# Everything behind the gating layer's mix on own and sample tokens only, in plain fp32 on column strips of 32

## The diff under test

From the output product of the gating layer on, only 96 columns of tokens are kept as operand: 64 own and 32 for samples (8 of them filled). Weights are used raw, in fp32, without the split into two parts. A product takes the 32 tokens of a strip as the loaded operand (128x32) and streams weights past it, and writes 32 partitions of the output: four strips cover 64 own tokens times two halves of the columns, and four more carry the sample tokens with a quarter of the columns each. For a block of 128x1024 weights of the MLP that is four matmuls of 512 columns and four of 256 in place of six of 512. The residual is copied into that packed layout by 10 small DMAs of GpSimd's queue while the gating layer is still at work; row norms are summed on ScalarE and folded across strips by a small matmul. The weights of the second MLP are laid out anew on the host so that a strip reads its half contiguously. The output y leaves in four stores instead of two.

```diff
-NATIVE = (range(B_Q, B_V), range(B_OUT, B_OUT + GB), range(B_SO, B_SO + GB))
+NATIVE = (range(B_Q, B_V), range(B_OUT, B_OUT + GB), range(B_SO, BLOCKS))
+UPS = 4
...
+            for g in range(DG):
+                sp.wait_ge(y_new, g + 2)
+                sp.dma_start(o["y"][:, XW * g:XW * g + QG], x_p[:, g, 0:QG]).then_inc(stored, 16)
+            sp.wait_ge(stored, 16 * 2 * DG)
 
...
+            pool.wait_ge(w_used, used(B_SV - 1))
+            pool.memset(x_p[:, :, QG:XW], 0.0).then_inc(pad_done, 1)
+            pool.memset(g_f[:, :, OWN:OC], 0.0).then_inc(pad_done, 1)
+            pool.dma_start(fold[:, :, :], i["fold"]).then_inc(fold_in, 16)
+            pool.wait_ge(x_new, 2 * DG)
+            pool.wait_ge(pad_done, 2)
+
+            def residual(dst, src, at, width):
+                pool.dma_start(dst, src.rearrange("p (g c) -> p g c", g=DG)[:, :, at:at + width]).then_inc(packed_in, 16)
+
+            for t in range(2):
+                residual(x_p[OWN * t:OWN * t + OWN, :, 0:QG], x1[OWN:P, :], QG * t, QG)
+            for j in range(P // SW):
+                for r in range(REQ):
+                    at = SW * j + NQ * r
+                    residual(x_p[at:at + NQ, :, QG:XW], x1[GAP * r:GAP * r + NQ, :], P * j, P)
...
+            def own_products(ks, x, last, own, smp, len_own, w_own, w_smp):
+
+                def of_own():
+                    for kk, k in enumerate(ks):
+                        for n in range(P // SW):
+                            at = SW * (n % 2)
+                            pe.matmul(ps[SW * n:SW * n + SW, own, 0:len_own], x[:, k, at:at + SW], w_own(kk, n // 2),
+                                      start=(k == 0), stop=(k == last), skip_group_check=True)
+
+                def of_samples():
+                    for kk, k in enumerate(ks):
+                        for n in range(P // SW):
+                            mm = pe.matmul(ps[SW * n:SW * n + SW, smp, 0:len_own // 2], x[:, k, OWN:OC], w_smp(kk, n),
+                                           start=(k == 0), stop=(k == last), skip_group_check=True)
+                    return mm
+
+                of_own()
+                return of_samples()
+
+            def own_group(b, ks, x, g):
+
+                pe.wait_ge(*raw_in(b))
+
+                def w_own(kk, t):
+                    return raw(b)[:, G * kk + QG * t:G * kk + QG * t + QG]
+
+                def w_smp(kk, n):
+                    return raw(b)[:, G * kk + P * n:G * kk + P * n + P]
+
+                own_products(ks, x, KT - 1, BANK_OWN[g], BANK_SMP[g], QG, w_own, w_smp).then_inc(w_used, 1)
+
+            def own_pair(b, k, x, last, own, smp):
+
+                pe.wait_ge(*raw_in(b))
+
+                def w_own(kk, t):
+                    return raw(b + kk)[:, G * t:G * t + G]
+
+                def w_smp(kk, n):
+                    at = G * (n // 2) + P * (n % 2)
+                    return raw(b + kk)[:, G * (n // 2):G * (n // 2) + G].rearrange("p (g c) -> p g c", g=DG)[:, :, at % QG:at % QG + P]
+
+                own_products((k, k + 1), x, last, own, smp, G, w_own, w_smp).then_inc(w_used, 2)
+
+            def turn_packed(src, g, bank, at):
+
+                for i in range(QG // P):
+                    out = ps[:, bank, :][:, 0:4 * OC].rearrange("p (t i c) -> p i t c", t=2, i=2)[:, i, :, 0:OWN]
+                    pe.transpose(out, src(g, P * i), ident)
+                out = ps[:, bank, :][:, 0:4 * OC].rearrange("p (j c) -> p j c", j=4)[:, :, OWN:OC]
+                return pe.transpose(out, src(g, at), ident)
+
+            def turn_xp(g):
+
+                pe.wait_ge(xp_new, g + 1)
+                turn_packed(lambda g, c: x_p[:, g, c:c + P], g, BANK_X[g], QG).then_inc(xp_turned, 1)
+
+            def fold_sums():
+
+                pe.wait_ge(xp_sq, 2 * DG)
+                pe.wait_ge(fold_in, 16)
+                for part in range(2):
+                    for g in range(DG):
+                        mm = pe.matmul(ps[:, 7, part:part + 1], fold[:, part, :], sums[:, DG * part + g:DG * part + g + 1],
+                                       start=(g == 0), stop=(g == DG - 1), skip_group_check=True)
+                mm.then_inc(xp_folded, 1)
+
...
-            native(B_SO, BANK_SO, lambda k: pe.wait_ge(gh_done, 1), lambda n: turn_gated(1) if n == 1 else None)
-            second_half(B_SO, BANK_SO, 2, 3)
-            mlp(1, B_UP1, B_DOWN1, 4)
+            for n, (g, block_of_group) in enumerate(FROM_X):
+                if n == 0:
+                    pe.wait_ge(gf_done, 2)
+                elif n == GB:
+                    pe.wait_ge(gf_done, 4)
+                if block_of_group == 0 and g == 1:
+                    pe.wait_ge(u_gelu, DG)
+                own_group(B_SO + n, range(KB * block_of_group, KB * block_of_group + KB), g_f, g)
+                if n == 1:
+                    turn_gated(1)
+                elif n == FIRST_DONE:
+                    turn_xp(0)
+
+            def turn_ap(part):
+
+                pe.wait_ge(ap_done, part + 1)
+                if part >= 1:
+                    pe.wait_ge(af_done, DG * part)
+                for g in range(DG):
+                    mm = turn_packed(lambda g, c: a_p[:, c:c + P] if c >= G else a_p[:, QG * g + c:QG * g + c + P], g,
+                                     BANK_A[g], G + P * g)
+                mm.then_inc(ap_turned, 1)
+
+            for part in range(UPS):
+                if part >= 2:
+                    pe.wait_ge(rp_done, 2 * (part - 1))
+                for k in range(0, KT, 2):
+                    if part == 0:
+                        pe.wait_ge(xf_done, k + 2)
+                    own_pair(B_UP1 + KT * part + k, k, x_f, KT - 1, BANK_OWN[part % 2], BANK_SMP[part % 2])
+                    if part == 0 and k == 0:
+                        turn_xp(1)
+                    elif part == 0 and k == 4:
+                        fold_sums()
+                    elif part >= 1 and k == 2:
+                        turn_ap(part - 1)
+            for k in range(0, FT, 2):
+                pe.wait_ge(af_done, DG * (k // KT) + (k % KT) // 4 + 1)
+                own_pair(B_DOWN1 + k, k, a_f, FT - 1, BANK_Y[0], BANK_Y[1])
+                if k == 2:
+                    turn_ap(UPS - 1)
 
...
+            for g in range(DG):
+                act.wait_ge(xp_new, g + 1)
+                for part, cols in enumerate((slice(0, QG), slice(QG, XW))):
+                    act.activation(junk[:, XW * g + cols.start:XW * g + cols.stop], x_p[:, g, cols], ACT.Square,
+                                   accum_out=sums[:, DG * part + g:DG * part + g + 1]).then_inc(xp_sq, 1)
+            act.wait_ge(xp_folded, 1)
+            rsqrt(r_p[:, :], ps[:, 7, 0:2], 1.0 / D, eps[:, 0:1], xp_r)
+            act.wait_ge(xp_r, 1)
+
+            for part in range(UPS):
+                act.wait_ge(w_used, used(B_UP1 + KT * (part + 1) - 1))
+                act.activation(relu_p[:, 0:G], ps[:, BANK_OWN[part % 2], :], ACT.Relu, scale=r_p[:, 0:1]).then_inc(rp_done, 1)
+                act.activation(relu_p[:, G:DG * XW], ps[:, BANK_SMP[part % 2], 0:QG], ACT.Relu, scale=r_p[:, 1:2])\
+                   .then_inc(rp_done, 1)
+                act.wait_ge(rp_done, 2 * part + 2)
+                if part >= 1:
+                    act.wait_ge(ap_turned, part)
+                act.activation(a_p[:, :], relu_p[:, :], ACT.Square).then_inc(ap_done, 1)
+
+            act.wait_ge(y_new, 1)
+            for g in range(DG):
+                act.dma_start(o["y"][:, XW * g + QG:XW * g + XW], x_p[:, g, QG:XW]).then_inc(stored, 16)
 
...
+            dve.wait_ge(packed_in, 16 * (2 + REQ * P // SW))
+            for g in range(DG):
+                dve.wait_ge(w_used, used(B_SO + (2 * GB if g else FIRST_DONE) - 1))
+                dve.tensor_tensor(x_p[:, g, 0:QG], ps[:, BANK_OWN[g], 0:QG], x_p[:, g, 0:QG], ALU.add)
+                dve.tensor_tensor(x_p[:, g, QG:XW], ps[:, BANK_SMP[g], 0:P], x_p[:, g, QG:XW], ALU.add).then_inc(xp_new, 1)
+                dve.wait_ge(xp_turned, g + 1)
+                for k in range(4 * g, 4 * g + 4):
+                    at = OC * (k % 4)
+                    dve.tensor_scalar(x_f[:, k, :], ps[:, BANK_X[g], at:at + OC], column(V_FFN[1] + k), None, ALU.mult)\
+                       .then_inc(xf_done, 1)
+            for part in range(UPS):
+                dve.wait_ge(ap_turned, part + 1)
+                for g in range(DG):
+                    k = KT * part + 4 * g
+                    dve.tensor_copy(a_f[:, k:k + 4, :], ps[:, BANK_A[g], 0:4 * OC].rearrange("p (k c) -> p k c", k=4))\
+                       .then_inc(af_done, 1)
+            dve.wait_ge(w_used, used(BLOCKS - 1))
+            dve.tensor_tensor(x_p[:, :, QG:XW], ps[:, BANK_Y[1], 0:QG].rearrange("p (g c) -> p g c", g=DG), x_p[:, :, QG:XW],
+                              ALU.add).then_inc(y_new, 1)
+            for g in range(DG):
```

(126 more changed lines are left out.)

## What the kernel has to compute

```python
def chunk_spatial_gate(h, w_in, ln_g, ln_b, w_s, b_s, w_out):
    z = jax.nn.gelu(h @ w_in)
    u, v = jnp.split(z, 2, axis=-1)
    v = layer_norm(v, ln_g, ln_b)
    w = jnp.where(causal, w_s[:, :lc, :lc], 0.0)
    mix = jnp.einsum("hij,ncjhd->ncihd", w, vc) + ...      # + b_s
    return (u * mix) @ w_out, v          # w_out 1024 x 1024

def sq_relu_mlp(h, w_up, w_down):        # 1024 x 4096, 4096 x 1024
    a = jax.nn.relu(h @ w_up)
    return (a * a) @ w_down

# layer 1, for prompt (xp) and samples (xs) alike
xp = xp + mix_p
xp = xp + sq_relu_mlp(rms_norm(xp, norm_ffn_g[layer]), w_ff_up[layer], w_ff_down[layer])
```

## Where the time went without the edit

| what | value |
|---|---|
| median of 3 runs | 377.13 us (376.84 to 377.85) |
| profiled execution, time / span of its slowest core | 378.0 us / 376.2 us |
| spans of the 8 cores | 372.2 to 376.2 us |
| busy: PE / PEld / DVE / ACT | 97% / 76% / 78% / 67% |
| chain that ended last | PE 90%, DMA 3%, DVE 3%, ACT 2% |
| bytes read from HBM by the core | 102.34 MB |
| rate in the 10 us stretches from 240 to 360 us | 310 to 358 GB/s, DMA share 0.95 to 1.01 |

### Profiler output for the unedited kernel

The page is one execution under the profiler, slowest core; times in us unless marked ns, Lnnn a source line. Parts: engine busy times, 40 slices in busy tenths (PEclk is TensorE's granted clock), DMA queues, the critical chain, the costliest instruction groups (busy, mean ns, idle before and its releaser), DMA issues.

```text
span 376.2 us, 4723 instructions; the slowest of 8 cores (372.2 to 376.2 us)
## 1 busy us (share of the span) xinstructions
PE 365.0 (97%) x1748; PEld 287.1 (76%) x1748; DVE 295.0 (78%) x408; ACT 251.2 (67%) x298; POOL 27.2 (7%) x38
## 2 busy tenths in 40 slices
PE   7799999999989999999999999999999999999996
PEld 7699588588867657888888788888568888888884
DVE  2298999997794645999877879889679997869770
ACT  2374634164374757999879677687878999885740
POOL 6002600032410000000000000000000000000000
PEclk9879999999998999999999999999999999999999
DMA  7999992943695139999999999999999999999920
GB/s 136 317 343 339 329 136 66 335 155 84 198 335 223 56 115 301 313 328 339 347 347 346 342 347 344 340 308 340 349 336 347 343 334 344 344 321 335 353 106 28
DMA packets 16278, 103.91 MB, mean 276 GB/s; under 512 B 2240, under 2 KB 2504, under 8 KB 4736
## 3 DMA queue, kind: packets, MB, share of 16 engines
q1 hardware_dynamic: 14544, 98.65, 79.3%
q0 software_dynamic: 1552, 4.41, 4.2%
q10 hardware_dynamic: 160, 0.56, 0.5%
HBM read 102.34 MB, written 1.27 MB: 275 GB/s over the span
## 4 chain that ended last, share of the span: by engine, by line
PE 90%; DMA 3%; DVE 3%; ACT 2%; SPq 1%; issue 1%
PE ps L502 23%; PE ps L504 23%; PE ps L503 23%; PE ps L495 5%; PE ps L757 4%; DMA xT<-in_x 3%; PE ps L801 2%; PE ps L546 2%; PE ps L650 1%; DVE soft L1334 1%; PE ps L617 1%; PE ps L775 1%; PE ps L590 1%; SPq L398 1%; PE ps L719 1%
## 5 line engine op out<-in xcount | busy, mean ns | idle before, releaser
L1150 DVE TENSOR_TENSOR w_lo<-w_raw,w_hi 128x2048 fp32r<-128x2048 f32 x78 | 175.2, 2287 | 19.1 <-ACT w_hi L885 18.9
L885 ACT ACTIVATE w_hi<-w_raw 128x2048 fp32r<-128x2048 f32 x78 | 146.5, 1912 | 19.5 <-DMA w_raw<-in_w 11.3
L502 PE MATMUL ps<-w_hi,x_hi 128*128 128x512 f32 x160 | 64.8, 405 | 0.6 <-DVE x_lo L1427 0.6
L504 PE MATMUL ps<-w_hi,x_lo 128*128 128x512 f32 x160 | 63.4, 396 | 0.0
L503 PE MATMUL ps<-w_lo,x_hi 128*128 128x512 f32 x160 | 63.3, 396 | 0.0
L502 PE MATMUL ps<-w_hi,a_hi 128*128 128x512 f32 x128 | 51.1, 399 | 0.0
L504 PE MATMUL ps<-w_hi,a_lo 128*128 128x512 f32 x128 | 50.7, 396 | 0.0
L503 PE MATMUL ps<-w_lo,a_hi 128*128 128x512 f32 x128 | 50.6, 396 | 0.0
L502 PEld LDWEIGHTS ps<-w_hi,x_hi 128*128 128x128 f32 x160 | 30.1, 188 | 7.9 <-issue 1.4
L504 PEld LDWEIGHTS ps<-w_hi,x_lo 128*128 128x128 f32 x160 | 30.1, 188 | 7.2
L503 PEld LDWEIGHTS ps<-w_lo,x_hi 128*128 128x128 f32 x160 | 30.2, 189 | 6.5
(11 more groups left out here) (227 smaller groups left out, 443.9 us busy)
## 6 DMA issues: line engine op xcount, KB each, us to landing
w_raw<-in_w SPq DMA_DIRECT2D x89, 1024.0 KB, 10.0
xT<-in_x SPq DMA_DIRECT2D x4, 512.0 KB, 11.6
cst<-in_cst SPq DMA_DIRECT2D x1, 1376.5 KB, 22.0
w_raw<-in_w SPq DMA_DIRECT2D x2, 512.0 KB, 9.2
ws<-in_ws POOLq DMA_DIRECT2D x1, 512.0 KB, 9.5
sgu_g<-in_sgu_g POOLq DMA_DIRECT2D x1, 512.0 KB, 10.1
sgu_b<-in_sgu_b POOLq DMA_DIRECT2D x1, 512.0 KB, 10.8
x<-in_xt ACTq DMA_DIRECT2D x1, 512.0 KB, 3.3
```

Source lines behind the costliest of these rows:

```text
L502: pe.matmul(out, hi, to_hi, start=first, stop=False)
L504: return pe.matmul(out, lo, to_hi, start=False, stop=last)
L885: act.activation(w_hi[hi_slot[m]][:, :, :], w_raw[slot[n // 2]][:, :, :], ACT.Copy).then_inc(hi_done, 2)
L1150: dve.tensor_tensor(w_lo[slot[n // 2]][:, :, :], w_raw[slot[n // 2]][:, :, :], w_hi[hi_slot[m]][:, :, :].bitcast(F32), ALU.subtract).then_ ...
```

## Expected

The weight stream was to bound the end: last landing 360.65 us, plus 1.2 us extra transfers, 1.9 us last pair, 3.5 us sums and store, 367.3 us span; about 1 us more as time. Forecast 368.0 us, range 364.5 to 372.5.

## On the chip

The edit saved 1.5% of the run time.

| | before | after |
|---|---|---|
| median | 376.99 us (8 executions) | 371.21 us (7 executions) |
| ratio | | 0.985, interval 0.9829 to 0.9871 |
| profiled execution, time / span of its slowest core | 378.0 / 376.2 us | 371.76 / 369.8 us |
| spans of the 8 cores | 372.2 to 376.2 us | 366.1 to 369.8 us |
| busy: PE / PEld / DVE / ACT | 97 / 76 / 78 / 67% | 96 / 66 / 59 / 49% |

A forecast was written before the change was run, and what follows sets the result against it.

The forecast's parts named there:

- four strips overlap: TensorE's products on strips of 32: four run at once, a block costing 0.43 us for own tokens, 0.21 for samples.
- The feared case of strips that don't overlap: Four fp32 strips run one after another: a pair takes 5.1 us, time about 450 us; chance of slower 0.05.
- the cost of a pair: TensorE's time for a pair of weight blocks in the changed stage: 1.3 to 1.7 us, less than its transfer.
- The bound of 2.6 us: TensorE's time for a pair if only two strips run together: 2.6 us, still less than its transfer.
- TensorE uses up its stock of loaded pairs soon after the gating layer and then waits for DMA: After the gating layer: TensorE, at 1.3 to 1.7 us a pair, outruns transfers of about 3.1 us.
- The view that the stream then sets the end: End of the kernel: the last landing, 360.65 us plus 1.2 us, plus a short tail, gives 367.3 us of span.
- the last landing: End of the weight stream: 360.65 us as before, plus an estimated 1.2 us for fold matrix and residual copies.
- one pair of 1.9 us behind it: TensorE's work after the last weights land: only the last pair, 1.9 us.
- 3.5 us for sums and store: Tail after the last pair: sums and store take 3.5 us, with three smaller additions in place of one.
- The step from span to time: From the 367.3 us of span to the kernel's time: about 1 us more.
- the 1 to 2 us that the prediction named for a fall: Last pair: a clock that falls while TensorE waits would double its cost, adding 1 to 2 us.

## Looking back

### Why the prediction was right, and where it was not

**The direction and the range held.** 368.0 us was forecast, 364.5 to 372.5 as range; measured were 371.2 us, from 377.0. The main cause is that TensorE got through the stage from the gating layer's output product to the last sums about 8.3 us sooner, in 100.1 us instead of 108.4 where no wait for weights is counted; some 7.5 us of this are less work, 0.8 us are two short waits for VectorE that are gone. Up to 2.3 us came back as waits for weights, and the sums and stores took 0.4 us more. That TensorE's work is the cause is shown by a kernel with everything changed but 0.21 us of empty products added to each pair and output block: TensorE's pace is again 2.80 us a pair, and the time is 380.8 us beside 377.7 for the kernel before, 8.7 us above the change's ratio for 8.5 us of added work. The gain does not come from the split that fell away: dropped alone, on full tiles of 128 tokens, it cost 21 us in one execution, since plain fp32 takes 3.44 us a pair there. The range owes something to luck: a pair of weight blocks cost TensorE up to twice what was reckoned, and still stayed 0.5 us below the 3.1 us of its transfer.

**Right: four strips overlap.** The prediction let the products on four strips of 32 output partitions run at the same time. A recorded plain fp32 instruction of 512 columns costs 0.43 us on the full array; sixteen of them on strips of 32 take 1.72 us, so four run at a time. The Trainium skill, TensorE: Matmul & The Clock Gate, in "Why this matters for your kernels", advises to put small outputs on separate 32-partition groups and reports 2.38 times for three of them; the traces here show four times for four. The feared case of strips that don't overlap, 5.1 us a pair by the prediction's count and 10.3 us by the instructions that there are, did not come.

**Wrong step: the cost of a pair.** The prediction put TensorE's time for a pair of weight blocks at 1.3 to 1.7 us; it is 2.58. It took each row of the trace for a product, but a plain fp32 product stands there as two instructions of 0.43 us for 512 columns: the sixteen rows on strips of 32 in the kernel before were eight products. A pair is 1.72 us for own tokens and 0.86 for samples. (The Trainium skill, FP8 and Floating Point Precision, in "TensorE Precision Notes", says that true fp32 takes four passes through the array; the trace comes near that in time, 0.86 us against 0.233 us for one fp32r product of 512 columns, 3.7 times.) The bound of 2.6 us, given for the case that only two strips overlap, happened to be the true cost, for another reason: that is luck.

**Wrong step: TensorE uses up its stock of loaded pairs soon after the gating layer and then waits for DMA.** At 2.58 us against 3.1 us for a transfer the stock lasted to about 354 us on the slowest core, so TensorE paced nearly the whole stage, and on one core it waited only 0.16 us. (1.05 MB at 331 GB/s are 3.17 us and not about 3.1, as the prediction had it; with the stream alone as the limit fifteen pairs came 3.09 us apart.) The view that the stream then sets the end was half right: both do. With 23 us of TensorE's products left out the ratio to the kernel before was 0.984, with the last four transfers (12 us) left out 0.984 as well, both no better within their intervals (0.978 to 0.990) than the change's 0.985; with both left out it was 0.969.

**The term of the sum that was mis-sized.** The sum had the last landing at 361.9 us, one pair of 1.9 us behind it, and 3.5 us for sums and store: 367.3 us of span, where 369.8 were measured. On the slowest core the last bytes of weights moved shortly before 362.5 us, so the landing was right to about half a microsecond, and so was the tail, 3.5 us. But TensorE had waited until 360.85 us for the pair before the last, was still at work on it, and began the last pair at 363.43 us; the last sums began at 366.28 us. What TensorE had left when the last data was there took about 3.9 us and not 1.9. The step from span to time, put at about 1 us, was 1.96 us in the profiled execution (1.8 before).

**The clock did not fall.** The granted clock stays at 1.00 (2.4 GHz) through the last stretch on the slowest core, so the 1 to 2 us that the prediction named for a fall did not come. Such a fall is real all the same: in the kernel that put the split back as idle work, TensorE stood still for 1.87 us from 291 us on, the granted clock of this core then fell to 0.50 (1.2 GHz) for some 3 us, and sixteen instructions took 3.26 us in place of 1.72.

### What to carry to other kernels

A cut in an engine's work pays only until the end of that work meets the last landing. TensorE's last product stood about 12 us behind the last landing in the kernel before: 8.3 us of less work paid, and the next 23 us paid nothing that could be measured. Before taking the cost of a product from a trace, count its instructions against the program: plain fp32 shows two per product. In this kernel dropping the three-product split for plain fp32 paid only together with fewer columns on strips side by side; on a full tile a pair costs 3.44 us in place of 2.80.

### What the runs showed of the hardware

- A plain fp32 product of 512 columns is recorded as two instructions, 0.43 us apart on the full array, and takes 0.86 us in all; an fp32r product of 512 columns starts 0.233 us after the one before (twelve in 2.80 us).
- Four strips of 32 output partitions run fully side by side in plain fp32: sixteen instructions of 512 columns in 1.72 us.
- The cores' streams end apart: with most sample products left out the last pair was started at 361.18 us on one core and at 366.75 us on another of the same execution, for the same bytes. These two cores had begun the stage 5.2 us apart (260.54 and 265.75 us).
- VectorE and ScalarE, in the kernel with the split put back as idle work busy with reads and writes of whole pairs (18.5 and 17.0 of 20 us), changed neither the 2.58 us a pair of TensorE nor the stream's share of 1.0.
- With the split put back as idle work TensorE stood still for 1.87 us on each core. On core 2 the granted clock then fell to 0.50 (294 to 297 us, 3.26 us in place of 1.72 for sixteen instructions), on core 4 likewise; on cores 3 and 5 it stayed at 1.00.
